# Turning the next block's rows in the middle of the up-projection, with their halves made in two pieces

**Trace summary.** How to read it: one execution, slowest core, us unless ns; L and a number is a source line. 1 busy time by engine, 2 the same in 40 slices (tenths; PEclk the granted TensorE clock), 3 DMA queues, 4 the chain that set the end, 5 groups by cost and what they waited for, 6 DMA issues and landing times. The chain is left out here.

```text
span 2249.6 us, 29900 instructions
## 1 busy us (share of the span) xinstructions
PE 2016.5 (90%) x9598; PEld 1663.8 (74%) x9599; DVE 1589.8 (71%) x2179; ACT 804.7 (36%) x1111; POOL 960.7 (43%) x682
## 2 busy tenths in 40 slices
PE   4999999999999999999999986999579999999910
PEld 4998888878788877888877875888457877777700
DVE  3988755997756997667998443555557677688747
ACT  3222342223342223342222223222246565577622
POOL 2446444445454455444445422333344344433400
PEclk9999999999999999999999997999789999999965
DMA  5323334423335323334323315447157678789668
GB/s 155 122 84 94 92 103 143 119 83 93 96 93 163 96 87 93 97 94 131 90 87 93 105 53 180 150 150 260 54 167 261 229 251 275 265 285 320 247 237 355
DMA packets 363163, 346.07 MB, mean 154 GB/s; under 512 B 19156, under 2 KB 326512, under 8 KB 361024
## 3 DMA queue, kind: packets, MB, share of 16 engines
q1 hardware_dynamic: 337968, 293.00, 40.4%
q0 software_dynamic: 16128, 34.39, 4.3%
q10 hardware_dynamic: 8976, 17.47, 2.1%
HBM read 303.09 MB, written 62.14 MB: 162 GB/s over the span
## 5 line engine op out<-in xcount | busy, mean ns | idle before, releaser
L497 POOL TENSOR_TENSOR w_lo<-raw,w_hi 128x1024 fp32r<-128x1024 f32 (+1 forms) x240 | 643.5, 2683 | 679.6 <-ACT w_hi L394 679.6
L158 PE MATMUL ps_mix<-h_hi,w_hi 128*128 128x512 f32 (+1 forms) x1696 | 635.3, 375 | 1.4 <-DVE h_lo L520 1.4
L159 PE MATMUL ps_mix<-h_lo,w_hi 128*128 128x512 f32 (+1 forms) x1696 | 635.5, 375 | 0.0
L160 PE MATMUL ps_mix<-h_hi,w_lo 128*128 128x512 f32 (+1 forms) x1696 | 632.6, 373 | 0.0
L538 DVE SCALAR_TENSOR_TENSOR acc<-u,conv_taps,acc 128x512 f32<-128x512 f32 x480 | 536.3, 1158 | 1.3
L158 PEld LDWEIGHTS ps_mix<-h_hi,w_hi 128*128 128x128 f32 x1696 | 319.3, 188 | 65.4 <-issue 1.9
L159 PEld LDWEIGHTS ps_mix<-h_lo,w_hi 128*128 128x128 f32 x1696 | 318.9, 188 | 61.5 <-issue 1.9
L160 PEld LDWEIGHTS ps_mix<-h_hi,w_lo 128*128 128x128 f32 x1696 | 319.8, 189 | 58.8
L394 ACT CAST w_hi<-raw 128x1024 fp32r<-128x1024 f32 (+1 forms) x240 | 240.4, 1003 | 244.9 <-PE ps_mix L160 244.9
L1500 DVE TENSOR_TENSOR w_lo<-w_raw,w_hi 128x1024 fp32r<-128x1024 f32 x128 | 150.8, 1220 | 40.4 <-ACT w_hi L1447 39.5
L158 PE MATMUL ps_moe<-w_hi,xg_hi 128*128 128x512 f32 x392 | 160.2, 409 | 20.3 <-DVE xg_lo L1554 15.5
(11 more groups left out here) (254 smaller groups left out, 2988.6 us busy)
## 6 DMA issues: line engine op xcount, KB each, us to landing
raw<-in_w_in SPq DMA_DIRECT2D x192, 512.0 KB, 3.8
w_raw<-in_w SPq DMA_DIRECT2D x128, 512.0 KB, 5.6
wd_raw<-in_w SPq DMA_DIRECT2D x32, 1024.0 KB, 7.2
y<-y SPq DMA_DIRECT2D x16, 1024.0 KB, 8.1
rows<-in_x SPq DMA_DIRECT2D x4, 2048.0 KB, 10.4
raw<-in_w_sc_out SPq DMA_DIRECT2D x32, 256.0 KB, 2.9
raw<-in_w_conv_out SPq DMA_DIRECT2D x16, 512.0 KB, 3.4
merged<-m ACTq DMA_DIRECT2D x4, 2048.0 KB, 11.7
```

Source lines behind the costliest of these rows:

```text
L158: pe.matmul(out, w_hi, x_hi, start=start, stop=False)
L159: pe.matmul(out, w_hi, x_lo, start=False, stop=False)
L160: return pe.matmul(out, w_lo, x_hi, start=False, stop=stop)
L497: pool.tensor_tensor(w_lo[s][:, 0:ks, :], raw[s][:, 0:ks, :], w_hi[s][:, 0:ks, :].bitcast(F32), ALU.subtract).then_inc(lo_made, 1)
```

**Starting point.**

- time, median of 3 runs: 2250.25 us (2247.67 to 2254.03)
- profiled execution, time / span: 2251.29 / 2249.6 us
- PE busy over the span: 2016.5 us (90%)
- DVE busy: 1589.8 us (71%)
- ACT busy: 804.7 us (36%)
- POOL busy: 960.7 us (43%)
- PE busy in 1700 to 2100 us: 386.1 of 400 us
- granted TensorE clock there: 1.00

**Task.**

```python
def run_block(args):
    tok, e = args
    xb = hf[tok]
    return (jax.nn.silu(xb @ w1[e]) * (xb @ w3[e])) @ w2[e]

out = lax.map(run_block, (buf_tok.reshape(n_blocks, DISPATCH_BLOCK), block_e))
out = out.reshape(P, D) * buf_w[:, None].astype(out.dtype)
y = jax.ops.segment_sum(out, buf_tok, num_segments=T)
```

**Patch.** The eight transposes of block b+1 now stand between the fourth and the fifth of the eight steps of the up-projection of b; they signal `turned` after each bank, so twice per block. `x_hi` and `x_lo` are made in two pieces of 512 columns: the first piece ahead of the sigmoid on ScalarE and ahead of the gating products on VectorE, the second at the old place. TensorE waits for the first piece ahead of step 0 and for the second ahead of the turn in the middle. GpSimd's wait for a free `xg` counts in the new units.

```diff
             def gather(b, i):
-                pool.wait_ge(turned, b + (CREDIT - 1))
+                pool.wait_ge(turned, b * 2 + (CREDIT - 2))
...
-            def x_high(b):
-                act.wait_ge(turned, b + (1 + CREDIT))
-                act.copy(x_hi[:, :, :].rearrange("p (a k) n -> p a (k n)", a=2), ps[:, 0:2, :]).then_inc(x_hi_done, 1)
+            def x_high(b, half):
+                act.wait_ge(turned, b * 2 + (half + 1 + CREDIT))
+                act.copy(x_hi[:, half * 4:half * 4 + 4, :].rearrange("p k n -> p (k n)"), ps[:, half, :]).then_inc(x_hi_done, 1)
...
                     for_next(split_13, p, pair)
+
+                x_high(b + 1, 0)
                 act.wait_ge(up_done, b + (1 + CREDIT))
                 act.activation(sig[:, :], ps[:, 4, 0:DE], ACT.Sigmoid).then_inc(sig_done, 1)
-                x_high(b + 1)
+                x_high(b + 1, 1)
                 read_y(b)
...
-            def x_low(b):
-                dve.wait_ge(x_hi_done, b + 1)
-                dve.tensor_tensor(x_lo[:, :, :].rearrange("p (a k) n -> p a (k n)", a=2), ps[:, 0:2, :],
-                                  x_hi[:, :, :].rearrange("p (a k) n -> p a (k n)", a=2).bitcast(F32),
+            def x_low(b, half):
+                k = slice(half * 4, half * 4 + 4)
+                dve.wait_ge(x_hi_done, b * 2 + (half + 1))
+                dve.tensor_tensor(x_lo[:, k, :].rearrange("p k n -> p (k n)"), ps[:, half, :],
+                                  x_hi[:, k, :].rearrange("p k n -> p (k n)").bitcast(F32),
                                   ALU.subtract).then_inc(x_read, 1)
...
                     for_next(split_13, p, pair, range(SPLIT_13 - 1))
+                x_low(b + 1, 0)
                 dve.wait_ge(sig_done, b + 1)
                 dve.tensor_tensor(sig[:, :], ps[:, 4, 0:DE], sig[:, :], ALU.mult).then_inc(hid_step, 1)
                 dve.wait_ge(hid_step, b + 1)
                 dve.tensor_tensor(hid[:, :], ps[:, 4, DE:2 * DE], sig[:, :], ALU.mult).then_inc(hid_ready, 1)
-                x_low(b + 1)
+                x_low(b + 1, 1)
...
                 for k in range(KD):
                     last = pe.transpose(ps[:, k // 4, (k % 4) * P:(k % 4 + 1) * P], xg[:, i, k * P:(k + 1) * P], ident[:, :])
-                last.then_inc(turned, 1)
+                    if k % 4 == 3:
+                        last.then_inc(turned, 1)
...
             def body(b, p, pair, new):
-                pe.wait_ge(x_read, b + 1)
-                for k in range(KD):
-                    if new and k % STEP_13 == 0:
-                        pe.wait_ge(w13_split[p], pair * SPLIT_13 + (k // STEP_13 + 1))
-                    last = three_products(pe, ps[:, 4, :], x_hi[:, k, :], x_lo[:, k, :],
-                                          w13_hi[p][:, k, :], w13_lo[p][:, k, :], k == 0, k == KD - 1)
+                for half in range(2):
+                    pe.wait_ge(x_read, b * 2 + (half + 1))
+                    if half:
+                        turn(b + 1)
+                    for k in range(half * 4, half * 4 + 4):
+                        if new and k % STEP_13 == 0:
+                            pe.wait_ge(w13_split[p], pair * SPLIT_13 + (k // STEP_13 + 1))
+                        last = three_products(pe, ps[:, 4, :], x_hi[:, k, :], x_lo[:, k, :],
+                                              w13_hi[p][:, k, :], w13_lo[p][:, k, :], k == 0, k == KD - 1)
                 last.then_inc(up_done, 1)
-                turn(b + 1)
```

More of the change, by code:

```diff
@@ L1488, in _ @@
             act.wait_ge(plan, N_PLAN)
-            x_high(0)
+            x_high(0, 0)
+            x_high(0, 1)
             blocks(act, body)
@@ L1578, in body @@
                     for_next(split_d, p, pair)
-            x_low(0)
+            x_low(0, 0)
+            x_low(0, 1)
             blocks(dve, body)
```

**Forecast.** TensorE was taken to set the expert stage's pace: 13 us removed plus 2 of smaller waits, less about 6 for the hidden rows, gave about 9 us gained and 2241.5 us, range 2234 to 2248.

**Outcome.** The edit hardly moved the run time (+0.3%).

The changed kernel takes 2258.61 us, median of 13 runs (2254.41 to 2258.75), against 2250.43 us for the kernel before in the same session (2246.98 to 2254.03): a ratio of 1.003, 95% interval 1.0021 to 1.0038, so about 8 us slower. The profiled execution has a span of 2256.9 us against 2249.6, at the same granted clock of 0.958. From 1700 to 2100 us, deep in the expert stage and at a granted clock of 1.00 in both, TensorE's busy time falls from 386.1 to 379.0 us. The work per block is nearly the same; what grew is the time in which TensorE stands still.

What follows compares the result with a forecast made beforehand.

Steps and rivals of the forecast that it cites:

- Of TensorE's idle time in the expert stage, 13.0 us is the wait for the low half of a block's rows.: Expert stage: of about 20 us TensorE idle time, 13.0 us is a block's first product waiting for late VectorE.
- The 13.0 us should go.: Block starts: first products need only the half made before the up-projection ended, the second 2.8 us later; 13.0 us removed.
- The turn moves into the up-projection, where it costs TensorE the same.: Up-projection: the row turn of 1.03 us moves inside it at unchanged cost to TensorE; no work is removed.
- The hidden rows come some 0.6 us later, and the wait for them grows to 5 to 8 us.: Gated hidden rows: a first half ahead of the sigmoid delays them 0.6 us; TensorE's wait grows from 0.6 to 5-8 us.
- Two pieces cost VectorE 0.15 us more a block.: Row halves on VectorE: two pieces of about 0.69 us replace one of 1.22, costing 0.15 us more per block.
- The way to slower that the prediction named: 32 new experts: wait moves to second half, hidden rows hold TensorE 0.6 us each, 19 us, about 2269 us; slower 0.05.

**Why the prediction was wrong.**

Forecast were 2241.5 us, range 2234 to 2248, with 0.70 for faster; measured were 2258.61 us, 8.2 us slower than before. The steps of the prediction follow, each in short.

*Of TensorE's idle time in the expert stage, 13.0 us is the wait for the low half of a block's rows.* This is the step that failed. The profile names that releaser, but of the 13 starts behind it only four, all of blocks that continue an expert, began within 0.06 us of the end of the low half; they are 1.2 us. The other 11.8 us stood at nine starts of a new expert, 0.87 to 0.92 us after the low half was done. The prediction's own two figures for one of them, done at 1846.70 and started at 1847.59, already left 0.89 us between. What ended last there is a chain on TensorE's own instruction stream, which the timeline leaves out: the wait for the gated hidden rows, then a branch or the end of a loop, then the loads of the next expert's two registers, then the up-projection. At the start at 1826.24 us the rows are ready at 1824.24, the branch starts 0.05 us later, and the two loads with their checks run from 1824.56 to 1825.98. The chain lasts 2.0 us from the hidden rows at the second expert of a pair and 2.4 us at the first, in the kernel before and in the changed one alike. With nothing changed but those loads put ahead of the wait, the kernel before took 2244.78 us against 2249.06, and at one late start the span from hidden rows to up-projection fell from 2.00 to 1.19 us.

*The 13.0 us should go.* The name went, the time did not: the first product of a block waits 26.4 us in the changed kernel, 17.8 of it under the name of a weight half and 8.6 as issue, at exactly the 31 starts of a further expert.

*The turn moves into the up-projection, where it costs TensorE the same.* True of its own 1.03 us and false of its neighbours. Behind the up-projection it gave the chain 1.03 us in which to run unseen; the kernel before had just enough of it, with 2.13 us between the hidden rows and TensorE's arrival at their transposes where VectorE is in time, and 1.25 us after the change. So gaps of 0.33 to 0.87 us opened at all 14 new experts that follow a continuing block. **This is the main cause of the slowdown**: over 40 starts of the stage, without its first and last four, the time from the up-projection before to these starts (13 of them) summed to 125.9 us before and 133.7 after, 7.8 us more. The rest nearly cancels: 2.4 us more at 13 starts of a new expert behind a new one (137.9 to 140.3), 2.3 less at 14 continuing blocks (135.0 to 132.7). That this comes so near to the 8.2 us measured for the whole is in part luck. In the changed kernel's trace the stage's first product also starts 4.8 us sooner (1644.24 for 1649.05 us), and the next three starts give 3.9 us of it back. And in the trace of the kernel before some register loads took longer than the usual 0.30 us: they are, by the lengths of similar starts, some 1.9 us of the 125.9 and 0.9 of the 137.9. With the turn alone moved the kernel took 2253.81 us against 2249.06; the same starts summed to 133.8 us, and those behind a new expert to 136.4, under the 137.9 of the kernel before.

*The hidden rows come some 0.6 us later, and the wait for them grows to 5 to 8 us.* Right that they are late and that it costs, wrong about where. Their own transposes waited 0.5 us in all; the delay goes through the same chain to the next up-projection. With both pieces put behind the gating products again, and the turn left in the middle, the kernel took 2253.45 us against 2250.05 of the kernel before, a loss of about 3 us where the full change loses 8. At the starts behind a new expert the sum fell from 140.3 to 136.3 us. So the first piece ahead of the gating is the second cause, some 5 us. Taken one after the other, each against the kernel before of its session, the steps are: two pieces at the old place 3.3 us faster, the turn moved beside them 6.7 us slower (to 3.4 slower than before), the first piece ahead of the gating 4.8 us slower (to 8.2). By the intervals of the ratios each of these is known to some 2 to 3 us.

*Two pieces cost VectorE 0.15 us more a block.* Right: 0.14 us. With the pieces alone, at their old place and with the old turn, the kernel took 2245.79 us, 0.14% faster than before (0.05 to 0.24%). The part of the idea that was sound, that a first half is enough to start with, is there; it was worth a few microseconds and not 13. Of the 4.0 us that the same 40 starts take less there (398.8 to 394.8), 1.8 stand at continuing blocks.

*The way to slower that the prediction named*, a wait that moves to the second half and hidden rows that hold TensorE for 0.6 us at each new expert, had the second half of it, in another place. The wait for the second half did not come.

The test of the whole: the changed kernel with the register loads put ahead of the wait took 2244.70 us, 13.9 us less than without, and no slower than the kernel before with the same edit (2244.78).

Three starts of the kernel before were later than the usual chain (at 1699.21, 1709.92 and 1729.79 us, 3.48, 2.96 and 3.25 us behind the hidden rows). There the register loads themselves took longer, 0.80 and 0.82 us at the first, 1.21 and 1.15 us for one of the two at the others (rows of TensorE's sequencer: ns min/median/max, first and last start us):

```profile
L1331 PEldq TENSOR_LOAD <-first x1: 1207/1207/1207, 1707.4 to 1707.4; - x1
L1331 PEldq TENSOR_LOAD <-first x1: 1152/1152/1152, 1727.4 to 1727.4; - x1
```

What stays open: why a register load takes 0.30 us at most places and up to 1.21 at a few, and whether the change would gain beside the moved loads, since those runs spread over 24 us.

**What to carry to other kernels.**

The releaser that a profile names is only the last event of those that it looks at. Take the time from its end to the start that it is said to release: where the same name stands once 0.06 us and once 0.87 us ahead of a start, the second is another's wait, and the one to look for is the event from which the distance is constant. Then ask the trace for the register loads and branches by their source lines, as a timeline may leave them out. On an engine whose loop loads registers, put those loads ahead of the last data wait of the body, and count work that stands between that wait's producer and the loads as cover before moving it away.

**What the runs showed of the hardware.**

- A branch or loop ends and two register loads behind a wait cost TensorE 2.0 to 2.4 us from the awaited result to the next product. With the loads moved ahead of the wait it was 0.54 to 0.59 us behind a branch alone and 0.98 with the end of the loop over the pairs, and into a continuing block it was 0.41. One load takes 0.30 us at most places, and 1.42 us pass for both with their addresses and checks. The lists of waits call the time issue or give it to whichever engine ended something meanwhile.
- TensorE's sequencer, though it runs ahead of the products, stood still at the wait for the hidden rows: in both kernels its next recorded instruction starts 0.052 to 0.054 us after them, in each of 49 blocks, and in the kernel before this was also so where TensorE reached the transposes only 2.13 us later.
- Matmul rows overlap: a product of 512 columns has 0.39 us in its row while the next starts 0.23 us later (1900 us and on, granted clock 1.00). The Trainium skill, "Perfetto Trace Analysis", § Tensor Engine Instruction (MATMUL, LD_WEIGHTS), says that the end of a row is an estimate of the profiler. The overlap of these rows agrees with that, and gaps on TensorE are best taken from start to start.
- In the changed kernel with the loads moved, where TensorE is no longer held by its own chain, the gather of the rows came late: a turn waited 2.21 us at 2052.56, while GpSimd waited 3.11 us for the transfer. From 2000 to 2100 us the DMA engines are at 0.87 of their time and 305 GB/s, and from 2020 to 2120 us gathers land in 4.2 to 8.4 us; the kernel before has 0.89 and 307 GB/s in the first stretch. So by these figures the transfers are no slower; that the rows are wanted sooner is argued and not shown. It may be a reason for the spread of those runs, which was not tried, and the kernel before with the loads moved has two such waits as well (2.4 us) while its runs spread over only 5 us.
